# A decoder layer on eight cores: the last tile's output projection placed after the third tile's FFN2, with fewer convolution taps on TensorE

## The diff under test

The output projection of tile 3 (`outp(3)`) is called after the whole of `ffn2(2)` and no longer from inside its last down projection; while it is placed, the `slow` queue (final norm of tile 2 and its stores) releases nothing. Tile 3's convolution has 6 of its 31 taps on TensorE, 8 before. The statistics step of tile 1's second sub-tile, for the mix norm, has a delay of 6 groups, 3 before. What follows a tile's projection (marking it as passed and one tick of two queues) is run by whichever of the two parts, glu or pin, is placed second.

```diff
-PE_TAPS = (6, 0, 0, NTAP)
+PE_TAPS = (6, 0, 0, 6)
...
         if c == KC - 1:
-            q.push(Step("nst", j, s, {"f": f}), 3 if f in ("mix", "ffn2") and 0 < j + (f == "ffn2") < NTILE else 1)
+            q.push(Step("nst", j, s, {"f": f}), 6 if (f, j, s) == ("mix", 1, 1) else
+                   3 if f in ("mix", "ffn2") and 0 < j + (f == "ffn2") < NTILE else 1)
             q.push(Step("rstd", j, s, {"f": f}))
...
         for dg in range(2):
-            if dg == 1 and amid is not None:
-                amid()
             w = self.dn(f, 1, dg)
...
         if chunks[-1] == CC - 1:
+            self.proj_part(j, s)
+
+    def proj_part(self, j, s):
+
+        self.parts[(j, s)] = self.parts.get((j, s), 0) + 1
+        if self.parts[(j, s)] == 2:
             self.passed.add(("proj", j, s))
             for q in (self.norms, self.slow):
                 self.tick_queue(q)
@@ -517,6 +523,7 @@
             if c == CC - 1:
                 self.pools.push(Step("phist", j, s, {}))
             self.pe(8, n, 0.0, False)
+        self.proj_part(j, s)
...
         self.outp(2)
         self.proj(3)
-        self.ffn2(2, lambda: self.outp(3))
+        self.ffn2(2)
+        self.slow.rate, rate = 0, self.slow.rate
+        self.outp(3)
+        self.slow.rate = rate
         self.ffn2(3)
```

More of the change, by code:

```diff
@@ L149, in __init__ @@
         self.wuse = {}
+        self.parts = {}
     def add(self, kind, j, s=None, **a):
@@ L400, in beginning, with ffn @@
             self.ups("ffn1", 0, 0, [self.gu("ffn1", 0, g, 2, g > 3)])
-    def ffn(self, f, j, middle=None, late=None, amid=None):
+    def ffn(self, f, j, middle=None, late=None):
         if f == "ffn1" and j == 0:
@@ L571, in build, with ffn2 @@
         self.place_weights()
-    def ffn2(self, j, amid=None):
+    def ffn2(self, j):
         def middle():
@@ L584, in late @@
                 self.add("warm", j, 0)
-        self.ffn("ffn2", j, middle, late, amid)
+        self.ffn("ffn2", j, middle, late)
         if j + 1 < NTILE and X_HOME[j + 1] != X_LATE[j + 1]:
```

## The program it belongs to

```python
x = x + 0.5 * swiglu(rmsnorm(x, ffn1_norm), ffn1_w_gate, ffn1_w_up, ffn1_w_down)
h = rmsnorm(x, mix_norm)
a, g, p = split(h @ w_in)                        # 512 channels each
u = a * sigmoid(g)
u = causal_depthwise_conv(u, conv_dw) + conv_dw_b     # 31 taps
conv_out = silu(layernorm(u, conv_ln_g, conv_ln_b)) @ conv_pw
mixed = trailing_means(p, (2, 4, 8, 16)) - p     # 4 channel groups
pool_out = (mixed @ pool_w) * pool_scale         # by group
x = x + concat(conv_out, pool_out) @ w_out
x = x + 0.5 * swiglu(rmsnorm(x, ffn2_norm), ffn2_w_gate, ffn2_w_up, ffn2_w_down)
y = rmsnorm(x, final_norm)
```

## Baseline

| what | value |
|---|---|
| time, median of 3 runs | 2290.01 us |
| time of the profiled execution | 2288.77 us |
| its span, slowest core | 2287.2 us |
| spans of the 8 cores | 2283.1 to 2287.2 us |
| TensorE busy | 2221.4 us (97%) |
| VectorE busy | 1396.3 us (61%) |
| ScalarE busy | 630.2 us (28%) |
| GpSimd busy | 166.6 us (7%) |

### Profiler output for the unedited kernel

How to read it: one execution, slowest core, us unless ns; L and a number is a source line. 1 busy time by engine, 2 the same in 40 slices (tenths; PEclk the granted TensorE clock), 3 DMA queues, 4 the chain that set the end, 5 groups by cost and what they waited for, 6 DMA issues and landing times.

```text
span 2287.2 us, 34536 instructions; the slowest of 8 cores (2283.1 to 2287.2 us)
## 1 busy us (share of the span) xinstructions
PE 2221.4 (97%) x11330; PEld 1119.9 (49%) x11485; DVE 1396.3 (61%) x1922; ACT 630.2 (28%) x1105; POOL 166.6 (7%) x255
## 2 busy tenths in 40 slices
PE   6999999999899999999999999999999999999998
PEld 3666654444556666444444444444444444444445
DVE  3222577886569888761258988874245888654214
ACT  4112433114621042341232113234133201433012
POOL 1131102100001310120010000020000000001000
PEclk9999999999999999999999999999999999999999
DMA  8989856723448893433361222443221122124423
GB/s 133 202 144 210 146 102 121 147 74 88 130 93 134 158 214 104 128 120 114 108 194 57 80 73 78 126 131 116 69 93 56 63 71 83 62 65 111 121 70 77
DMA packets 146651, 255.49 MB, mean 112 GB/s; under 512 B 24368, under 2 KB 93360, under 8 KB 146480
## 3 DMA queue, kind: packets, MB, share of 16 engines
q0 software_dynamic: 93104, 87.94, 23.4%
q1 hardware_dynamic: 53088, 165.24, 23.0%
q10 hardware_dynamic: 288, 0.10, 0.0%
HBM read 234.06 MB, written 65.08 MB: 131 GB/s over the span
## 4 chain that ended last, share of the span: by engine, by line
PE 93%; DVE 3%; issue 2%; ACT 1%; DMA 1%; DVEq 0%; POOL 0%; SPq 0%; ACTq 0%; POOLq 0%
PE bank L816 91%; PE bank L873 2%; DVE hT L1060 1%; DMA wr<-ffn_w_up 1%; PE bank L881 0%; DMA x<-xT 0%; DVE psc L1144 0%; DVE x L1107 0%; DVE x L1115 0%; DVE ub L1125 0%; DVE lnT L1207 0%; DVE x L1084 0%; ACT tmpf L969 0%; ACT sq L924 0%; ACT L994 0%
## 5 line engine op out<-in xcount | busy, mean ns | idle before, releaser
L816 PE MATMUL bank<-hT,wr 128*128 128x512 bf16 (+1 forms) x7102 | 1411.8, 358 | 22.3 <-DVE hT L1060 15.8
L816 PEld LDWEIGHTS bank<-hT,wr 128*128 128x128 bf16 x7200 | 701.5, 98 | 724.0 <-issue 30.7
L816 PE MATMUL bank<-actT,wr 128*128 128x512 bf16 (+2 forms) x3213 | 617.4, 352 | 2.2
L1095 DVE TENSOR_TENSOR actT<-bank,tmpf 128x512 bf16<-128x512 f32 (+1 forms) x396 | 251.4, 635 | 479.0 <-PE bank L816 423.6
L1178 DVE SCALAR_TENSOR_TENSOR cacc<-ub,vecs_sb,cacc 128x1024 f32<-128x1024 bf16 (+1 forms) x432 | 541.9, 1282 | 0.0
L966 ACT ACTIVATE tmpf<-bank 128x512 f32<-128x512 f32 (+1 forms) x396 | 217.8, 551 | 1111.0 <-PE bank L816 1084.6
L816 PEld LDWEIGHTS bank<-actT,wr 128*128 128x128 bf16 x3256 | 316.8, 97 | 297.7 <-issue 1.9
L1115 DVE SCALAR_TENSOR_TENSOR x<-bank,x 128x512 f32<-128x512 f32 (+2 forms) x296 | 182.4, 619 | 216.8 <-PE bank L816 215.5
L1060 DVE SCALAR_TENSOR_TENSOR hT<-x,vecs_sb,rst 128x512 bf16<-128x512 f32 (+1 forms) x216 | 136.4, 691 | 13.6 <-ACT rst L954 13.5
L924 ACT ACTIVATE sq<-x 128x512 bf16<-128x512 f32 (+2 forms) x192 | 96.0, 551 | 114.6 <-DVE x L1115 86.2
L1290 POOL DMA_DIRECT2D outT<-x x56 | 30.2, 542 | 1060.0 <-DVE x L1084 1056.4
(11 more groups left out here) (78 smaller groups left out, 682.5 us busy)
## 6 DMA issues: line engine op xcount, KB each, us to landing
wr<-wc_ffn_g SPq DMA_DIRECT2D x60, 512.0 KB, 4.6
wr<-wc_ffn_u SPq DMA_DIRECT2D x60, 512.0 KB, 4.7
wr<-wc_ffn_d SPq DMA_DIRECT2D x48, 512.0 KB, 4.1
x<-xT POOLq DMA_DIRECT2D x48, 256.0 KB, 17.3
wr<-ffn_w_gate POOLq DMA_DIRECT2D x19, 512.0 KB, 10.8
wr<-ffn_w_up POOLq DMA_DIRECT2D x19, 512.0 KB, 11.9
wc_ffn_g<-wr SPq DMA_DIRECT2D x18, 512.0 KB, 6.8
wc_ffn_u<-wr SPq DMA_DIRECT2D x18, 512.0 KB, 6.8
```

The source lines that it names most:

```text
L816: ins = pe.matmul(bank(u)[:, 0:n], lhsT=l, rhs=r, start=(i == 0), stop=(i == len(pairs) - 1))
L1095: dve.tensor_tensor(out=actT[:, a["fl"], sl], in0=bank(a["u2"])[:, 0:n], in1=tmpf[a["t"] % NTMP][:, 0:n], op=ALU.mult).then_inc(s_ac, mark ...
```

## A guess before measuring

The prediction took TensorE to bound the kernel where the change acts, busy 20.89 of 21.00 us behind the last output projection. Its terms, 3.4 + 8 - 1 + 4 = 14 us saved, gave 2276 us, range 2268 to 2286.

## Measured

Change in run time: -0.59%.

The kernel after takes 2276.01 us in the median, with four of six executions between 2275.09 and 2276.28 us. Its ratio to the kernel before is 0.9941, 95% interval [0.9929, 0.9953], so it is faster by 0.6%, about 13.5 us of 2290. In every series here some executions have two or more cores of a die that ran at a lower clock and took 20 us or far more longer (they lift the median of the six of before to 2337.24 us), so the ratio goes by the others, and what follows is read from stretches of cores at the full clock.

A forecast was written before the change was run, and what follows sets the result against it.

The forecast's parts named there:

- the later statistics step: Second tile's statistics matmuls: delayed three groups, most of their 4.13 us wait for a square goes; 4 us saved.
- the two terms of the move: Last tile's output projection placed later: 8 us saved at its normalization stop, 1 us charged for statistics no longer covered.
- Fewer taps: Last tile's convolution: six taps in place of eight drop 16 matmuls of 0.215 us on TensorE; 3.4 us saved.
- The stop for the normalization: Between the last output projection's halves: 7.39 us wait for ub plus slow matmuls, 10 us together; 8 us saved.
- The last sub-tile's statistics uncovered: Second half's statistics lose their cover, but 4 up groups of the first half stand ahead of first use; 1 us charged.
- The way to the slower side: Moved projection: added taps delay normalization, TensorE stands as before, uncovered statistics add some 10 us stop; about 2294 us.

## Afterwards

### Why the prediction was right or wrong

The main cause of the gain is that the normalization of the last tile's convolution no longer stops TensorE in the middle of the output projection. That takes both the later place of the projection and the held queue. Before, TensorE stood 7.39 us there for ScalarE's last normalized piece, and the 15 matmuls of the next 6.00 us ran at a granted clock of 0.52, which costs 2.8 us more. After, TensorE runs through at a clock of 1.00. The stretch that holds the projection (from the last down projection of the third tile's FFN2 to the first of the fourth tile's) became 7.9 us shorter on core 0 (5.1 to 7.9 us over the eight cores), the largest part of the 12.5 us by which the profiled span fell. With the projection moved and the final-norm queue held as in the change, but taps and statistics step as before, it took 151.34 us in place of 159.59 us. The other parts are 3.5 us from 16 fewer matmuls and 2.2 us from the later statistics step; the rest of the span was 1.1 us longer, by scatter.

The forecast was 14 us less, 2276 us, in a range of 2268 to 2286 us; the ratio of 0.9941 is 13.5 us. The total came out by luck in part. The steps that failed are the held queue, which the sum put at nothing without a reason and without which the gain is lost; the later statistics step, put at 4 us, which gave 2.2 us; and the two terms of the move, off in opposite directions. Point by point:

- Fewer taps, 3.4 us: the stretch of the convolution became 3.5 us shorter. With six taps and the projection at its old place it was the same 3.5 us, but the later normalization made two stops of 11.19 and 8.76 us in place of the one of 7.39 us, and the kernel took 2301.55 us, some 13 us more than before. So the term was right only beside the move. The forecast had named the 10 us of added VectorE work as what could fill the new slack, and with 19 us gained it did not: the move with eight taps saved 8.3 us in its stretch on core 0, and with six taps 7.9 us.
- The stop for the normalization, 8 of 10 us to be saved: mis-sized. All of it went. The stop is absent from the trace after, and the clock is 1.00 in its place.
- The last sub-tile's statistics uncovered, charged at 1 us: mis-sized. On core 0 the 10.2 us that went and the 7.9 us by which the stretch fell leave 2.3 us, and the trace shows 2.04 us of them as three waits for hT, the scaled input of the ups. On core 1 the clock fell behind the same waits, which cost 1.7 us more (153.41 against 151.70 us). The step that failed is that four groups of ups of the first half would nearly cover the statistics: the norm's root has to get through ScalarE between their silus, with three table loads of 1.28 us, and VectorE does released steps of the final norm between the hT. What share each has is not shown. The two errors of the move nearly cancel: 7 us forecast, 7.9 us measured on core 0 and 5.1 us on core 1.
- The later statistics step, 4 us: mis-sized. With the later step as the only change its stretch was 2.2 us shorter on core 0. The forecast looked at the wait that would go and allowed too little for the one behind it: with the three groups moved ahead, TensorE stood 1.99 and 2.89 us for free banks, and the matmuls after the second stop were as slow as those after the old one (1.36 us for four of 347 columns).
- The held queue: left out of the sum altogether, though it is in the diff, and the gain depends on it. With the queue running during the moved projection, and all else as in the kernel after, the stretch that holds the projection was 18.5 us longer, and the kernel took 2291.88 us at best. A sum-of-squares matmul of the final norm then stood in the middle of the projection and waited 8.18 us for VectorE. With six taps this stretch took 174.77 us at the old place, 170.19 us moved with the queue running, and 151.70 us moved with the queue held, against 159.59 us before: the move without the hold is worth 4.6 us there and leaves the kernel no faster than before. With eight taps the two were not told apart.
- The way to the slower side, a normalization that ends too late for the moved projection as well, did not happen. Its own terms, 2290 - 3.4 - 4 + 10, give 2292.6 us, and 2295.4 us with 2.8 us for the slow matmuls behind such a stop; the 2294 us forecast for it lie between. A stop of that size in the moved projection did exist, by another step: the final norm's, with the queue running.

So the total was near, by terms of which one was left out and three were off by 1.3 to 2.2 us on core 0, in both directions. The total is no evidence for each of them.

The price of a slow clock was taken from the trace before, 0.215 us for a matmul of 512 columns at full clock, and held. TensorE: Matmul & The Clock Gate in the Trainium skill, section "Wait — 56ns, not 53.3ns?", has 215.7 ns from start to start for 512 columns when warm and 426.7 ns when cold. The traces agree: 97 matmuls took 20.89 us at a clock of 1.00, and with the queue running four of them took 1.70 us from start to start (2011.36 to 2013.06 us) at 0.50.

### What to carry to other kernels

Where one ordered list feeds every engine, moving a block of matmuls also moves it past whatever the queues have ready at the new place: a single small matmul whose data was 8 us away stopped TensorE for 8.2 us here and left some 2.4 us of slow matmuls behind it; with the later stops the released steps made the stretch 18.5 us longer, more than twice what the move gained. Price a stop of TensorE with the slow matmuls behind it, and look at what the moved block had been covering. A change of how much work VectorE gets can be worth a gain or a loss by where its deadline is: two taps fewer on TensorE saved 3.5 us with the deadline 19 us later (estimated from 88 matmuls of 0.215 us), and made the kernel 13 us longer without.

### What the runs showed of the hardware

Two cores with the same waits can get different clocks. After the three waits for hT (0.27, 1.48 and 0.29 us) core 0 kept a granted clock of 1.00 and core 1 did not; it was 0.72 over 6 us from the second wait on. The windows of core 1 of the kernel after:

```profile
2038.00:2044.00 6.00, 4.24 (x19) 1.65 (x17) 6.00 (x10) 1.11 (x2) 0.00 (x0) 1.00 0.00 0
2044.00:2050.00 6.00, 5.71 (x19) 2.27 (x19) 0.98 (x2) 2.00 (x3) 0.00 (x0) 0.72 0.00 0
```

Here 19 matmuls take 5.71 us, where the full clock would need 4.1 us. So a stop of 2 us can cost 2 us or nearly 4, in one execution of one program.

In the kernel after, a table load of ScalarE took 1.28 us and nothing more that the trace shows: the load at 2035.34 us begins as the instruction before it ends (2034.71 + 0.61 us), and the activation behind the load at 2032.10 us starts 0.02 us after its end. ScalarE: Activation LUTs in the Trainium skill, section "What ACT_TABLE_LOAD costs", gives 1283 ns for the load, which agrees, and some 1380 ns of drain with each switch to another set, of which these rows show none; the measurement decides.
